# Two decoder layers: the general rounds placed ahead of the straight path, four projections placed within attention, both normalisations ahead of routing

### What is the reference?

```python
for l in range(DEPTH):
    h = x @ w_in[l]                                   # split into u, q, k, v, qm
    u, q, k, v, qm = jnp.split(h, list(SPLITS), axis=-1)
    y_pool = multiscale_pool(u, w_pool[l], pool_scale[l])
    y_dsa  = dilated_attention(rotary(q), rotary(k), v)      # 8 heads of 64
    y_mem  = memory_attention(qm, mem @ w_k, mem @ w_v)      # 4 heads of 64
    mix = jnp.concatenate([y_pool, y_dsa, y_mem], axis=-1) @ w_out[l]
    x = layer_norm(ALPHA * x + mix, ln1_g[l], ln1_b[l])
    top_idx, top_w = route(x, w_router[l], router_bias[l])   # 8 of 64 experts
    ffn = routed_experts(x, top_idx, top_w, ...) + swiglu(x, shared weights)
    x = layer_norm(ALPHA * x + ffn, ln2_g[l], ln2_b[l])
```

### What was edited?

The general rounds are written first in each engine's program, once for each layer with semaphores of their own, and each engine branches over them at its start. The count is loaded after the 17th expert pair, and the branch at the end of a layer goes to the block of code written next. VectorE waits for the last combination behind that branch instead of ahead of it. In the second layer the load of memory tokens waits for one event less. On TensorE the projections `values`, `pool_inputs` and `memory_queries` and the output projection of the second tile (`project(2)`, `project(3)`) move to other places within attention. VectorE normalises both tiles before it chooses experts for either, and the last splits and weights move behind the first selection matrices.

```diff
@@ -120,8 +120,8 @@
         f += [(f"s{2 * c}", 4), (f"s{2 * c + 1}", 5)]
         f += {0: [("u", 2)], 1: [("qm", 3)], 2: [("pooled", 2)], 3: [("pmix", 3)],
               4: [("wo0", 2), ("wo1", 3)]}.get(c, [])
-        f += [(f"pT{2 * c}", 6), (f"pT{2 * c + 1}", 7), (f"o{c}", c % 2)]
-    f += [("wo2", 4), ("xTb0", 6), ("xTb1", 7), ("wo3", 5), ("logit0", 0), ("sh0", 2), ("xTb2", 6), ("xTb3", 7)]
+        f += [(f"pT{2 * c}", 6), (f"pT{2 * c + 1}", 7), (f"o{c}", c % 2 if c < 4 else 0)]
+    f += [("wo2", 1), ("xTb0", 6), ("xTb1", 7), ("wo3", 4), ("logit0", 0), ("sh0", 2), ("xTb2", 6), ("xTb3", 7)]
     f += [("logit1", 1), ("sh1", 3), ("cum", 0), ("shT", 6)]
     return f + [(f"acc{i}", i) for i in range(4)]
...
@@ -348,28 +342,49 @@
         def free_at(l, name):
             return read[BANK_OF[name]], ORDER[l, name] + 1
 
-        def pairs_of_pass(base, body, start=0):
+        def pairs_of_pass(base, body, start=0, ahead=None):
 
             for q in range(start, PAIRS):
                 body(base + q, q, q % 3, q % 2, q // 3, q == 0, q == PAIRS - 1)
-
-        def passes(eng, l, run, skipped):
-
-
-            run(main, l, None)
+                if q == PAIRS // 2 and ahead is not None:
+                    ahead()
+
+        count_in = {}
+
+        def load_count(eng, l):
+
             eng.wait_ge(route_rd, l + 1)
             stand_alone(eng)
-            cnt = eng.value_load(counts_i[0:1, 0:1], min_val=0, max_val=S)
-            with eng.If(cnt > SLOTS):
-                eng.wait_ge(main.comb, l * PAIRS + PAIRS)
-                stand_alone(eng)
-                with eng.Fori(0, ROUNDS - 1) as r:
-                    run(more, l * (ROUNDS - 1) + r, l * (ROUNDS - 1) + r)
-                eng.nop()
-            with eng.Else():
-                skipped(more.per_layer)
-                eng.nop()
-
+            count_in[eng.engine, l] = eng.value_load(counts_i[0:1, 0:1], min_val=0, max_val=S)
+
+        def place(eng, name):
+            return f"{name}_{eng.engine}".replace(".", "_")
+
+        def body_of(eng, name):
+            return nc.body(place(eng, name), valid_engines=[eng.engine])
+
+        def more_rounds(eng, run):
+
+
+            eng.br(place(eng, "on"))
+            for l in range(DEPTH):
+                with body_of(eng, f"more{l}"):
+                    eng.wait_ge(main.comb, l * PAIRS + PAIRS)
+                    stand_alone(eng)
+                    with eng.Fori(0, ROUNDS - 1) as r:
+                        run(more[l], l, r, r)
+                    eng.br(place(eng, f"on{l}"))
+
+        def begin(eng, l, within):
+
+            within.enter_context(body_of(eng, f"on{l - 1}" if l else "on"))
+
+        def branch(eng, l, within):
+
+            eng.br_lt(count_in[eng.engine, l], SLOTS + 1, on_true=place(eng, f"on{l}"), on_false=place(eng, f"more{l}"))
+            within.close()
+            if l == DEPTH - 1:
+                nc.switch_bb(place(eng, f"on{l}"))
 
...
             for l in range(DEPTH):
-
+                begin(sp, l, within)
+                last = (l - 1) * PAIRS + PAIRS - 3
                 if l:
-                    last = (l - 1) * PAIRS + PAIRS - 3
                     sp.wait_ge(main.h_full, last + 1)
-                    sp.wait_ge(main.y_full, 2 * last + 2)
...
@@ -417,6 +451,8 @@
                 if l == 0:
                     sp.dma_start(cst[:], consts).then_inc(const_in, 16)
                     sp.dma_start(bo[:], before_ones).then_inc(const_in, 16)
+                else:
+                    sp.wait_ge(main.y_full, 2 * last + 2)
                 chunk(l, 2)
                 if l:
                     sp.wait_ge(main.y_full, 2 * (l * PAIRS - 1))
...
@@ -787,48 +800,50 @@
 
                 pe.wait_ge(qk_sb, 4 * l + 3)
                 scores(0)
-                pool_inputs(0)
-                pe.wait_ge(qk_sb, 4 * l + 4)
-                for name in ("v0", "v1"):
-                    pe.wait_ge(*read_at(l, name))
+                values(0)
                 scores(1)
-                pool_inputs(1)
+                values(1)
                 if l == 0:
                     pe.wait_ge(setup_done, 1)
                 turn_probs(0)
+                pe.wait_ge(qk_sb, 4 * l + 4)
                 scores(2)
-                memory_queries(0)
+                pool_inputs(0)
+                for name in ("v0", "v1"):
+                    pe.wait_ge(*read_at(l, name))
                 outputs(0)
-                memory_queries(1)
                 turn_probs(1)
                 scores(3)
+                pool_inputs(1)
+                outputs(1)
+                memory_queries(0)
+                turn_probs(2)
+                memory_queries(1)
+                outputs(2)
+                turn_probs(3)
                 pool_tokens()
-                outputs(1)
-                turn_probs(2)
                 for name in ("qm", "kmT", "vm"):
                     pe.wait_ge(*read_at(l, name))
                 scores(4)
+                outputs(3)
                 pool_channels()
-                outputs(2)
-                turn_probs(3)
+                project(0, [2, 3, 4, 5])
+                project(1, [2, 3, 4, 5])
+                turn_probs(4)
                 scores(5)
                 project(0, [0, 1])
                 project(1, [0, 1])
-                outputs(3)
-                project(0, [2, 3])
-                project(1, [2, 3])
-                turn_probs(4)
-                project(0, [4])
-                project(1, [4])
                 outputs(4)
+                project(2, [0, 1, 2, 3, 4, 5])
                 turn_probs(5)
-                project(0, [5])
-                project(1, [5])
-                outputs(5)
                 project(0, [6])
                 project(1, [6])
+                outputs(5)
+                project(2, [6])
                 project(0, [7])
                 project(1, [7])
+                project(2, [7])
+                project(3, [0, 1, 2, 3])
...
-                project(2, [0, 1, 2, 3, 4, 5])
                 turn_tile(0)
-                project(2, [6, 7])
+                project(3, [4, 5])
                 router(0)
-                project(3, list(range(KD)))
+                project(3, [6, 7])
...
                 pe.wait_ge(split_rd, 2 * l + 2)
-                passes(pe, l, run, skipped)
+                run(main, l, l, None)
+                branch(pe, l, within)
...
-                evac(l, "v0", vv[:, 0, :])
-                evac(l, "v1", vv[:, 1, :])
...
                 exps(0)
+                evac(l, "v0", vv[:, 0, :])
                 exps(1)
-                evac(l, "u", uu.rearrange("p t n -> p (t n)"))
+                evac(l, "v1", vv[:, 1, :])
                 turned(0)
                 exps(2)
                 heads_out(0)
+                turned(1)
+                exps(3)
+                evac(l, "u", uu.rearrange("p t n -> p (t n)"))
+                heads_out(1)
+                turned(2)
                 evac(l, "qm", qmT.rearrange("p k s -> p (k s)"))
-                for c in range(1, HEAD_PAIRS):
-                    turned(c)
-                    if c + 2 < HEAD_PAIRS:
-                        exps(c + 2)
-                    heads_out(c)
+                heads_out(2)
+                turned(3)
+                heads_out(3)
+                exps(4)
+                turned(4)
+                exps(5)
+                heads_out(4)
+                turned(5)
+                heads_out(5)
...
                 turned_tile(0)
                 split(0, 0)
                 exp_logits(0)
-                split(0, 1)
                 turned_tile(1)
                 split(1, 0)
                 exp_logits(1)
                 prepare(ACT.Silu)
-                split(1, 1)
+                split(0, 1)
                 shared_silu(0)
                 shared_silu(1)
                 evac(l, "shT", hT)
-                passes(act, l, run, skipped)
+                split(1, 1)
+                run(main, l, l, None)
...
                 build_sel(0)
                 if round_ is None:
-                    l = layer[0]
+                    split_residual(l, 1)
+                    split_last(l, 0)
                     split_last(l, 1)
+                    weights(l, 0)
                     weights(l, 1)
                     count_slots(l)
...
+            def last_norm(l):
+                dve.wait_ge(main.comb, l * PAIRS + PAIRS)
+                for t in range(NT):
+                    residual_stats(l, 1, t, (f"acc{2 * t}", f"acc{2 * t + 1}"))
+                for t in range(NT):
+                    normalised(l, 1, t)
+
+            within = ExitStack()
+            more_rounds(dve, run)
             for l in range(DEPTH):
-                layer[0] = l
+                begin(dve, l, within)
                 if l:
+                    last_norm(l - 1)
...
                 maxima(0)
-                for c in range(HEAD_PAIRS):
-                    if c + 1 < HEAD_PAIRS:
```

(120 more changed lines are left out.)

### Where does the old version spend its time?

The page is one execution under the profiler, slowest core; times in us unless marked ns, Lnnn a source line. Parts: engine busy times, 40 slices in busy tenths (PEclk is TensorE's granted clock), DMA queues, the critical chain, the costliest instruction groups (busy, mean ns, idle before and its releaser), DMA issues.

```text
span 1273.4 us, 18674 instructions
## 1 busy us (share of the span) xinstructions
PE 1209.4 (95%) x8032; PEld 555.1 (44%) x8032; DVE 426.8 (34%) x1198; ACT 335.5 (26%) x637; POOL 9.5 (1%) x20
## 2 busy tenths in 40 slices
PE   7989989999999999999799898999999999999993
PEld 6764443443344334333286644433433343334330
DVE  0334623223322333232243535232333233323334
ACT  0032222223222322232211421232223222322220
POOL 0000000000000000000010000000000000000000
PEclk9999999999999999999999999999999999999997
DMA  9934269999999999999974314799999999999970
GB/s 393 423 141 164 83 280 427 430 431 433 428 428 427 428 428 430 430 428 430 420 320 199 147 52 165 323 431 427 424 430 430 432 429 426 430 429 430 433 339 35
DMA packets 26721, 452.56 MB, mean 355 GB/s; under 512 B 2944, under 2 KB 3072, under 8 KB 5504
## 3 DMA queue, kind: packets, MB, share of 16 engines
q1 hardware_dynamic: 26624, 451.21, 83.9%
HBM read 450.15 MB, written 1.05 MB: 354 GB/s over the span
## 4 chain that ended last, share of the span: by engine, by line
PE 88%; DVE 5%; DMA 3%; issue 2%; ACT 1%; POOL 0%; DVEq 0%; SPq 0%
PE bank L579 35%; PE bank L605 18%; PE bank L500 8%; PE bank L525 7%; PE bank L733 4%; PE bank L665 3%; DMA slots<-in_dense 3%; PE bank L591 2%; PE bank L633 2%; PE bank L549 1%; PE bank L684 1%; PE bank L694 1%; PE bank L639 1%; PE bank L673 1%; PE bank L512 1%
## 5 line engine op out<-in xcount | busy, mean ns | idle before, releaser
L605 PE MATMUL bank<-slots,scratch 128*32 128x512 f32 x2048 | 233.0, 595 | 2.3 <-issue 2.3
L579 PE MATMUL bank<-slots,xT 128*64 128x512 f32 x1024 | 226.1, 594 | 1.0 <-ACT xT L893 1.0
L579 PE MATMUL bank<-slots,scratch 128*64 128x512 f32 x1024 | 226.0, 594 | 0.0
L1154 DVE SCALAR_TENSOR_TENSOR scratch<-bank,small,scratch 128x512 f32<-128x512 f32 x128 | 96.1, 751 | 248.7 <-ACT scratch L893 248.7
L893 ACT ACTIVATE scratch<-bank,small 128x512 bf16<-128x512 f32 x128 | 88.0, 688 | 159.0 <-PE bank L605 159.0
L500 PEld LDWEIGHTS bank<-scratch 128*128 128x128 bf16 x1536 | 107.7, 146 | 50.4 <-issue 49.7
L893 ACT ACTIVATE scratch<-bank 128x512 f32<-128x512 f32 (+2 forms) x122 | 67.2, 562 | 232.5 <-PE bank L500 76.8
L579 PEld LDWEIGHTS bank<-slots,xT 128*64 128x64 f32 x1024 | 69.3, 137 | 130.6 <-issue 129.3
L579 PEld LDWEIGHTS bank<-slots,scratch 128*64 128x64 f32 x1024 | 69.2, 137 | 129.4 <-issue 129.4
L500 PE MATMUL bank<-scratch 128*128 128x128 bf16 x1536 | 117.1, 227 | 0.3
L605 PEld LDWEIGHTS bank<-slots,scratch 128*32 128x32 f32 x2048 | 60.7, 109 | 121.2 <-issue 117.2
(11 more groups left out here) (125 smaller groups left out, 707.1 us busy)
## 6 DMA issues: line engine op xcount, KB each, us to landing
slots<-in_w_gu SPq DMA_DIRECT2D x64, 4096.0 KB, 22.9
slots<-in_w_dn SPq DMA_DIRECT2D x64, 2048.0 KB, 21.0
slots<-in_dense SPq DMA_DIRECT2D x32, 1024.0 KB, 13.8
r<-in_pool_mat SPq DMA_DIRECT2D x2, 1024.0 KB, 18.8
r<-in_ln_g SPq DMA_DIRECT2D x4, 512.0 KB, 3.7
r<-in_ln_b SPq DMA_DIRECT2D x4, 512.0 KB, 5.5
slots<-in_shared_dn SPq DMA_DIRECT2D x2, 1024.0 KB, 4.9
scratch<-in_memt SPq DMA_DIRECT2D x2, 512.0 KB, 5.7
```

Of the source, the lines that this page charges most:

```text
L579: m = pe.matmul(H[64 * a:64 * a + 64, :], xg[B % 2][:, k, j, a, :], GU[g][:, a, :, k, :], start=k == 0, stop=k == KD - 1)
L605: m = pe.matmul(Y[half][r0:r0 + 32, :], hT[:, kc * P + 64 * a + 32 * t:kc * P + 64 * a + 32 * t + 32], DN[g][:, a, kc, half * 512:(half + ...
L1154: dve.scalar_tensor_tensor(yres[:, half * 512:(half + 1) * 512], Y[half][:, :], wslot[:, b:b + 1], ysp[:, 0, half * 512:(half + 1) * 512], ...
```

### How fast was the old version?

| what | value |
|---|---|
| time, median of three runs | 1277.61 us (1277.03 to 1278.42) |
| the profiled execution, its own time | 1275.16 us |
| its span | 1273.4 us |
| TensorE busy | 1209.4 us (95%) |
| TensorE busy in 190 to 615 us (experts, layer 0) | 424.44 of 425 us |
| TensorE busy in 60 to 90 us | 25.25 of 30 us |
| longest wait of TensorE in it, at the first pooling projection (L684) | 4.8 us |
| same matmuls right after that wait, and in the next group of 16 | 5.16 us, 3.65 us |
| TensorE busy in 690 to 730 us (attention, layer 1) | 37.36 of 40 us |
| granted clock in 615 to 640 us | 0.82 |
| pieces of layer 1: scores of a memory pair, outputs, pool channels, four slices of a projection | 1.13, 0.87, 1.08, 3.70 us |
| second memory projection (L639, 32 matmuls) | 7.07 us |
| VectorE: a split of the residual (L1080, L1084), the weights of a tile | 1.1 to 1.2 us, 1.4 us |
| VectorE idle between normalisation of tile 1 and its next work, layer 0 | 2.9 us |

### Did it help?

New time over old: 1.0051, so slower.

The changed kernel takes 1284.8 us, the median of eight runs (1280.25 to 1286.37), and the kernel before 1277.49 us. The ratio is 1.0051, 95% interval [1.0038, 1.0064]: about half a per cent slower, as forecast in direction, and 3.3 us above the predicted time. The ratio is taken over the fast runs, without one execution of the kernel before at 2770.8 us, so it is not quite the quotient of the two medians.

What follows compares the result with a forecast made beforehand. The experts keep TensorE busy without a gap, so only attention, routing, the turn of the layers and the end could change. Terms summed as -10 + 2 x 7 = +4, so 1281.5 us, range 1273 to 1289.

Steps and rivals of the forecast that it cites:

- The experts leave nothing to gain: Expert stages of both layers: TensorE is busy there without a gap, so the change cannot act on them.
- The end gives 4 us: Between last combination and first normalisation, 4.3 us: VectorE will branch while the combination still runs, -4 us.
- The turn from layer 0 to layer 1: TensorE stands 5.29 us there: a branch to the next block may leave part, and the slow clock shrinks, -4 to -5.
- The first layer gains about 1 us on balance: Pooling projection's 4.75 us wait shrinks, but the branch at the start delays first transfers perhaps as much: about -1.
- The second chunk of output weights: Second output projection: the stand of 2.52 us grows to about 5, +3 per layer, about +1.5 each for slow clock.
- Routing costs 2 us in each layer: Tile 0's expert choice, 5.4 us on VectorE, moves behind the second normalisation; 2.9 us idle saved: +2 per layer.
- The wait for the first normalised tile: Ahead of routing in each layer: waiting for the first normalised tile adds about 0.5 us each.

### Why was the prediction right in direction and short in size?

**Main cause.** The new order of work in attention and routing makes TensorE wait in two places in each layer, and that outweighs what the new code layout gains. With the layout alone and the old order the kernel took 1270.8 us, below the 1278.4 us of the kernel before beside it; with both it took 1284.8 us. The two places: TensorE waits 7.59 us per layer for VectorE's count of slots (3.58 before), as the last splits and the weights now stand ahead of the count, and with the count moved ahead of them alone the kernel took 1265.4 us; and it waits 4.46 and 4.66 us for the second chunk of output weights (1.44 and 2.52 before), with slow matmuls behind, and with that chunk loaded ahead of the norm vectors alone it took 1271.0 us. By the rows of both layers the growth of the two waits and the slow matmuls behind them are about 18 us; part of it comes back at other waits, above all at the first pooling projection.

**The experts leave nothing to gain.** Right: 454.87 us per layer from the first expert matmul to the end of the last combination, before and after.

**The end gives 4 us, as VectorE branches while the last combination still runs.** Right: the last normalisation began 4.27 us after the last combination and begins 0.03 us after it.

**The turn from layer 0 to layer 1 gives 4 to 5 us, as a branch to the next block may leave part of TensorE's stand there.** Mechanism right, size too small: 7.7 us. Nothing is left of the stand of 5.29 us, and the first memory projection takes 7.47 in place of 9.85 us. With the branch to the next block and the count loaded long before, the queues that the profile calls instruction move nothing in 642 to 650 us, and moved four packets in 629 to 636 us of the kernel before; how much of the stand was the branch and how much the load of the count is not shown for TensorE. The Trainium skill, "Runtime: NRT & Kernel Launch", section "Instruction fetch mechanics", says that a taken branch whose target is outside the window of fetched pages waits for a fetch. The traces agree: the branch over the general rounds stands 2.73 us on SyncE at the start and stood 2.74 us on VectorE at the end of the kernel before, while the branch to the next block shows no stand.

**The first layer gains about 1 us on balance.** Failed. It was taken that the branch at the start would delay the first transfers by about as much as the shorter wait at the pooling projection saves. The first matmul came 6.6 us later: SyncE's branch of 2.73 us, a first issue of 2.18 in place of 0.39 us and a landing of the first weights of 8.33 in place of 6.31 us. The wait at the first pooling projection gave only 1.1 us back (4.75 to 3.68 us) and its matmuls 1.5 us (5.16 to 3.69 us). With SyncE's first loads issued ahead of its branch the first matmul came at 8.16 us and the kernel took 1278.0 us.

**The second chunk of output weights: a stand of about 5 us, +3 in each layer, +1.5 for the slow clock.** Right in kind and in sum: +3.0 and +2.1 us of standing, and 6.72 and 5.37 us, at a granted clock of 0.53 and 0.67, for matmuls that take 3.70 us at 1.00. The slow clock in layer 0 cost twice what was forecast, 3.0 us.

**Routing costs 2 us in each layer because the choice of experts for tile 0 now stands behind the second normalisation.** Failed in its cause, though the direction was right: the wait for the count grew by 4.0 us in each layer. The choice is not in the chain of waits of the changed kernel; it lies under TensorE's router and shared projections. With the choice for the first tile put back ahead of the second normalisation, and nothing else, the wait stayed at 7.59 us; the choice then held the second tile's residual, and the kernel took 1299.5 us, 14.7 us more. What holds TensorE are 6.9 us of splits and weights (794.58 to 801.43). Of these, 4.0 us had been done ahead of the second choice, while TensorE was busy, and that move was put at nothing.

**The wait for the first normalised tile: +0.5 in each layer.** It was +0.85 (0.68 to 1.53 us).

Put together: the turn gave about 3 us more than forecast, the first layer with its start cost about 5 more and routing about 4 more. That turns the forecast of +4 us into about +10, which is what the two profiled executions differ by (9.5 us in span); the medians differ by 7.3 us. That the forecast came within 3.3 us of the measured time owes something to misses that cancelled: the turn's gain was put too low, the start's and routing's costs too.

### What carries over to other kernels?

When a branch is moved, count its cost where it lands: the jump at the start showed no cost on TensorE, VectorE and ScalarE, which had nothing to do yet, and delayed every transfer on SyncE, where it stood ahead of the first load. Before work is moved within a chain, look for the one small instruction that another engine waits for, here a count that frees a bank, and keep it ahead of bulk work that nobody waits for yet. When a consumer is moved nearer to the event that releases its load, the load's whole latency, here 11 to 12 us from the release to the first matmul with it, must still fit between the two.

### What did the runs show of the hardware that was not expected?

A branch to the block written next leaves no stand on TensorE: the first matmul of layer 1 starts as the combination ends (641.16 + 2.74 = 643.90, next start 643.84). The branch over the general rounds stood 2.42 to 3.40 us on SyncE in the five kernels that have it ahead of the first load. The Trainium skill, "Advanced Engine Details and Errata", section "Control Flow Timing", has about 51 ns for a branch and about 108 ns for compare-and-branch; the branch to the next block is consistent with that, and for the branch over the general rounds the measured 2.42 to 3.40 us decide.

A stand of about 4.5 us at the second output projection costs about half of itself again: the eight matmul instructions behind it took 5.3 to 6.8 us in place of 3.70 in four kernels, while after the stands of 1.44 and 2.52 us in the kernel before the same form kept its full speed (1.96 us for four). The price does not follow the length of the stand alone: at the shared down projection the 16 matmul instructions took 8.50 to 9.39 us behind stands of 3.58 us and 8.59 to 10.16 us behind stands of 7.59 us, in place of 7.11.

The first issue on SyncE's queue behind that branch took 2.10 to 2.45 us in those five kernels, against 0.39 us where the load stands ahead of the branch. The traces do not show what that time is spent on. The first matmul comes at 12.81 to 14.14 us in these kernels.
